# One decoder layer on one core: other filler products in the opening, and another order of two small loads

### Which function is being tuned?

```python
h = rms_norm(x, norm1_g[l])
proj = h @ w_in[l]
(nq, nkc, nvc, nks, nvs, nkw, nvw, ngate, gq, gk, gv, glr, gr) = jnp.split(proj, split_points, axis=-1)
nsa_out = nsa_mixer(...)
gla_out = gla_mixer(...)
x = x + jnp.concatenate([nsa_out, gla_out], axis=-1) @ w_out[l]
x = x + moe_ffn(rms_norm(x, norm2_g[l]), ...)
```

### Which lines change?

A region `warm` of 128x128 is cleared by VectorE as its first instruction. On TensorE the ten turns of the identity go. In their place stand six ordinary 128-column products of that region with itself into bank 7. Then TensorE waits for the identity and for norm1's row, turns the row, and does two more such products; only then come x's turns. After the second turn of each half block, and after each block, one product of 64 columns of the region is put in, six in all. In ScalarE's queue the low-rank columns go first and norm1's row second; the columns count on `w_low` now (`glrw` goes). The lower half of the first slice is split into two DMAs, on `w_low` and `w_mid`; L1498 starts with the first of them and the low-rank columns (`w_low` at 32) and waits for `w_mid` ahead of its third piece.

```diff
+        warm = at("warm", [P, P], F32, a_at)
...
                 if i == 0:
-                    sp.dma_start(dst[:, 0:4, :], src[:, 0:4, :]).then_inc(s["w_low"], 16)
+                    sp.dma_start(dst[:, 0:2, :], src[:, 0:2, :]).then_inc(s["w_low"], 16)
+                    sp.dma_start(dst[:, 2:4, :], src[:, 2:4, :]).then_inc(s["w_mid"], 16)
...
+            act.dma_start(front_slot(0)[:, :, 280:280 + RANK], split_k(w_in[0])[:, :, GLR_AT:GLR_AT + RANK])\
+                .then_inc(s["w_low"], 16)
             act.dma_start(grows[:], norm1_g[0].rearrange("(k p) -> k p", p=P)).then_inc(s["grows1"], 16)
-            act.dma_start(front_slot(0)[:, :, 280:280 + RANK], split_k(w_in[0])[:, :, GLR_AT:GLR_AT + RANK])\
-                .then_inc(s["glrw"], 16)
...
+            link(V.memset(warm[:], 0.0))
             dve.wait_ge(s["g1_full"], 1)
...
+            def idle_product(n=P):
+                mm(banks[7][:, 0:n], warm[:], warm[:, 0:n], start=True, stop=True)
+
+            pe.wait_ge(s["dve"], 1)
+            for n in range(6):
+                idle_product()
             pe.wait_ge(s["const"], 2)
-            for n in range(10):
-                tp(banks[7][:, 0:P], ident[:], ident[:])
+            pe.wait_ge(s["grows1"], 16)
+            tp(banks[4][:, 0:DK], grows[:], ident[0:DK, 0:DK]).then_inc(s["g1_full"], 1)
+            idle_product()
+            idle_product()
             for ti in range(NT):
                 pe.wait_ge(s[f"xin{ti}"], 16)
                 for half in range(2):
                     for k in range(4):
                         c = 4 * half + k
                         last = tp(banks[2 * ti + half][:, k * P:(k + 1) * P], xr[:, ti, c * P:(c + 1) * P], ident[:])
+                        if k == 1:
+                            idle_product(CAP)
                     last.then_inc(s["xt_full"], 1)
-                if ti == 0:
-                    pe.wait_ge(s["grows1"], 16)
-                    tp(banks[4][:, 0:DK], grows[:], ident[0:DK, 0:DK]).then_inc(s["g1_full"], 1)
+                    idle_product(CAP)
...
-            pe.wait_ge(s["glrw"], 16)
             pe.wait_ge(s["g1t"], 1)
...
-                    pe.wait_ge(s["w_low"], 16)
+                    pe.wait_ge(s["w_low"], 32)
...
+                        if (half, ti, k) == (0, 0, 2):
+                            pe.wait_ge(s["w_mid"], 16)
```

More of the change, by code:

```diff
@@ L266, in decoder_layer @@
         s = {n: ctx.enter_context(nc.semaphore("s_" + n)) for n in (
-            "xin0 xin1 w_low grows1 grows g1_full g1t xt_full xt ms_x rsx proj_full proj small const act dve rope sin "
-            "late rows_full tables glrw glrt_full glrt decay_full absz loga bexp dec qd qdt_full qdt at_full ats "
+            "xin0 xin1 w_low w_mid grows1 grows g1_full g1t xt_full xt ms_x rsx proj_full proj small const act dve rope sin "
+            "late rows_full tables glrt_full glrt decay_full absz loga bexp dec qd qdt_full qdt at_full ats "
             "u_full sta sgr grg o_full gsq glaout kx_full kx post_full post tb h_full sigh hid ht_full hidt "
```

### What does the profiler show before the change?

How to read it: one execution, slowest core, us unless ns; L and a number is a source line. 1 busy time by engine, 2 the same in 40 slices (tenths; PEclk the granted TensorE clock), 3 DMA queues, 4 the chain that set the end, 5 groups by cost and what they waited for, 6 DMA issues and landing times.

```text
span 1056.8 us, 12109 instructions
## 1 busy us (share of the span) xinstructions
PE 1015.2 (96%) x4965; PEld 409.4 (39%) x4965; DVE 311.4 (29%) x711; ACT 167.2 (16%) x324; POOL 15.8 (1%) x42
## 2 busy tenths in 40 slices
PE   9999999999999999999999999999999999999998
PEld 6555654333333333333233333333333333333333
DVE  1666675222212222222222222222112221222222
ACT  2433422111101111111011001111111110111111
POOL 4100000000000000000000000000000000000000
PEclk9999999999999999999999999999999999999999
DMA  9992599999999999999999999999999999999997
GB/s 293 361 381 85 215 368 378 419 426 432 431 430 429 433 433 426 433 433 433 432 429 433 434 432 429 432 434 432 429 434 433 430 429 431 431 432 429 422 424 288
DMA packets 37187, 426.37 MB, mean 403 GB/s; under 512 B 3927, under 2 KB 12207, under 8 KB 20513
## 3 DMA queue, kind: packets, MB, share of 16 engines
q1 hardware_dynamic: 35120, 424.52, 95.8%
q0 software_dynamic: 704, 1.04, 0.5%
q10 hardware_dynamic: 1328, 0.33, 0.1%
HBM read 424.83 MB, written 1.05 MB: 403 GB/s over the span
## 4 chain that ended last, share of the span: by engine, by line
PE 66%; DMA 30%; DVE 2%; issue 1%; ACT 0%; SPq 0%; DVEq 0%
PE bank L1859 26%; DMA pair<-in_w_down 26%; PE bank L1871 15%; PE bank L1426 5%; DMA pair<-in_w_gate_up 4%; PE bank L1893 4%; PE bank L1835 3%; PE bank L1701 2%; PE bank L1885 2%; PE bank L1843 1%; PE bank L1878 1%; PE bank L1498 1%; PE bank L2095 1%; PE bank L1458 1%; PE bank L1485 1%; PE bank L1468 1%
## 5 line engine op out<-in xcount | busy, mean ns | idle before, releaser
L1859 PE MATMUL bank<-pair,xs 128*64 128x512 f32 x2032 | 446.3, 594 | 20.3 <-DMA pair<-in_w_gate_up 19.2
L1859 PEld LDWEIGHTS bank<-pair,xs 128*64 128x64 f32 x2032 | 142.2, 137 | 319.1 <-issue 286.0
L1871 PE MATMUL bank<-pair,sig 128*64 128x512 f32 x960 | 212.4, 594 | 13.3 <-DMA pair<-in_w_down 13.3
L1319 DVE COPY gu<-bank 128x512 f32<-128x512 f32 x32 | 36.3, 1134 | 413.9 <-PE bank L1859 413.9
L1871 PEld LDWEIGHTS bank<-pair,sig 128*64 128x64 f32 x960 | 72.4, 137 | 149.1 <-issue 143.7
L794 ACT COPY gu<-bank 128x512 f32<-128x512 f32 x32 | 36.2, 1133 | 457.7 <-PE bank L1859 457.7
L903 DVE TENSOR_TENSOR xs<-bank,gt 128x512 f32<-128x512 f32 x31 | 21.4, 691 | 220.5 <-PE bank L1843 220.5
L1426 PE MATMUL bank<-stage,xt 128*128 128x512 f32 x160 | 72.2, 598 | 0.0
L1893 PE MATMUL bank<-ys,pgt 64*128 64x512 f32 x248 | 61.6, 615 | 0.0
L1835 PE MATMUL bank<-xr,onehot 128*64 128x512 f32 x248 | 58.5, 592 | 0.0
L799 ACT COPY ys<-bank 128x512 f32<-128x512 f32 x31 | 18.1, 585 | 206.4 <-PE bank L1871 206.4
(11 more groups left out here) (338 smaller groups left out, 524.9 us busy)
## 6 DMA issues: line engine op xcount, KB each, us to landing
pair<-in_w_gate_up SPq DMA_DIRECT2D x51, 4096.0 KB, 40.9
pair<-in_w_down SPq DMA_DIRECT2D x24, 4096.0 KB, 38.9
pair<-in_w_gate_up SPq DMA_DIRECT2D x20, 2048.0 KB, 12.8
pair<-in_w_down SPq DMA_DIRECT2D x18, 1024.0 KB, 12.2
stage<-in_w_in SPq DMA_DIRECT2D x5, 2048.0 KB, 19.0
pair<-in_w_down SPq DMA_DIRECT2D x4, 2048.0 KB, 31.0
pair<-in_w_gate_up SPq DMA_DIRECT2D x8, 1024.0 KB, 7.6
stage<-in_w_out SPq DMA_DIRECT2D x2, 2048.0 KB, 13.4
```

Of the source, the lines that this page charges most:

```text
L1319: V.tensor_copy(gu[:, 1, :].rearrange("p (i q) -> p q i", i=FQ), up_banks[1][:].rearrange("p (q i) -> p q i", i=FQ)).then_inc(s["gu_lo"], 1)
L1859: last = mm(up_banks[a][b * CAP:(b + 1) * CAP, :].rearrange("p (q i) -> p q i", i=FQ), xs[:, k, :], cols[:, b], start=k == 0, stop=k == DK ...
L1871: last = mm(down_bank[b * CAP:(b + 1) * CAP, :], actf[:, kk % FQ, kk // FQ, :], row[:, 512 * b:512 * (b + 1)], start=kk == 0, stop=kk == D ...
```

### How fast was the old version?

| | us |
|---|---|
| median of 3 runs | 1060.52 |
| lowest, highest | 1058.54, 1060.62 |
| span of the profiled execution, first to last instruction | 1056.8 |
| TensorE busy in that span | 1015.2 (96%) |
| VectorE, ScalarE, GpSimd busy | 311.4, 167.2, 15.8 |
| transfers | 426.37 MB, mean 403 GB/s |

### What did the forecast say?

TensorE alone was taken to bound the first 45 us, its delay carried 1:1 to the end. Span 1056.8 + 1.2 (first slice ending at 18.7 instead of 17.5) + 3.7 (median above span) = 1061.7 us, range 1057.8 to 1064.0.

### Did it help?

New time over old: 1.0027, so close to no change.

| | us |
|---|---|
| before, median of 8 runs | 1059.07 (1058.54 to 1060.62) |
| changed, median of 8 runs | 1062.34 (1060.28 to 1064.63) |
| ratio, 95% interval | 1.0027 (1.0016 to 1.0038) |
| span of the profiled execution | 1061.2, its run 1062.94 |

The change is slower by 0.27%, which is 2.9 us; the two medians differ by 3.3. The forecast was 1061.7, the time lies in its range and moved the way the sum said, but by more than the 0.2% under which I had put most of the chance, and by over twice the +1.2 us of the sum.

The account below looks back on a forecast made before the run.

Parts of the forecast that it names:

- the sum: TensorE's opening added up: row at 5.6, clock rise at 10.1, first slice ending at 18.7 instead of 17.5, so +1.2 us.
- The base: The time before, to which +1.2 was added: profiled span 1056.8 plus 3.7, the distance to the runs' median of 1060.52.
- The row's landing: Norm1's row, queued behind the low-rank columns in ScalarE's queue, lands at 5.2 to 6.1 us, taken as 5.6.
- The early row: Rival, chance 0.20: norm1's row lands at 3.2 to 3.9, L1498 ends at 15.6, -1.9 us, total 1058.6.
- what the prediction cited against its own forecast: Skill's rule that DMA engines alternate between queues packet by packet, so the row wouldn't sit out both halves of x.
- the row's place decides: ScalarE's load swap and norm1's turn ahead of x decide: x's turns start at 6.65 us instead of 4.36.
- The extra products: On TensorE, two of 128 columns after norm1's turn, 0.85 us, and six of 64 between x's turns, 1.28 (0.64 to 2.6).
- The block of turns and fillers: 16 turns of x plus the 64-column products on TensorE: 4.70 us at the lower clock, over at 10.7 with the rise.
- clock from the first burst, held across the stop: Rival, chance 0.15: the six products ahead of x raise the clock, L1498 ends at 16.5, -1.05 us, total 1059.5.
- 1:1 carry: A delay of TensorE's opening reaches the kernel's end in full, factor 1, with bounds 0.5 and 1.
- The slow drain: Rival, chance 0.20: the row lands at 7.4 behind slowly draining low-rank columns, +3.0 us, total 1063.5.
- a first turn of x after 7.4: Sign in the profile after: if TensorE's first turn of x comes later than 7.4 us, the row landed late behind slow low-rank columns.

Follow-up runs that it names:

- e4: The changed kernel with twelve instead of six products ahead of the wait for norm1's row; ratio 1.0023 to the kernel before.
- e7: The changed kernel without the two products behind the row's turn and the six between x's turns; ratio 0.9999 to the kernel before.
- e10: The changed kernel with twelve products ahead of the wait, and none behind the row's turn or between x's turns; ratio 0.9986 to the kernel before.
- e1: The changed kernel with ScalarE's two loads in their old order, norm1's row first and low-rank columns second; ratio 1.0005 to the kernel before.
- e2: The changed kernel, loads still swapped, but norm1's row turned between x's two blocks as before the change; ratio 1.0002 to the kernel before.
- e5: The changed kernel, loads still swapped, with norm1's row turned between x's blocks and no extra products once x has landed; ratio 0.9994 to the kernel before.
- e6: The changed kernel with 22 turns of the identity instead of the products ahead of the wait for norm1's row; ratio 1.0024 to the kernel before.
- e9: The kernel before with only its ten turns of the identity replaced by six products on a cleared region; ratio 0.9997 to the kernel before.
- e8: The changed kernel with seven products ahead of x, norm1's row turned between x's blocks, no products after x's landing; ratio 0.9979, median 1056.84.

### Why was the prediction right, and what was wrong in it?

*The time.* That 1061.7 came within 0.7 us of 1062.34 is in part luck: two errors cancel. The change was forecast at +1.2 and is 2.9 by the ratio. The base was 1.4 too high: 1060.52 is the median of three runs, that of eight is 1059.07. The 3.7 us that the sum added to the span held scatter as well. Wherever a run of the kernel before lists both, its time is 1.67 to 1.80 above its own span, so a span of 1056.8 is a run of about 1058.5, the lowest of the eight.

With the row turned ahead of x and late, four kernels make a square:

| ratio to before | wait left open | wait filled |
|---|---|---|
| products after the row | 1.0027, 1.0040 | 1.0023 (e4) |
| none after the row | 0.9999 (e7) | 0.9986 (e10) |

*The row's landing.* Right in mechanism and at the late end of its bounds: 6.08 and, the second time, about 5.7, where 5.2 to 6.1 was said and 5.6 taken. The early row (0.20) fell. It doesn't follow that what the prediction cited against its own forecast fell with it, the Trainium skill in "DMA: Bandwidth & Descriptors", section Queues, rings and completion order. A packet, as the Trainium skill uses the word there, is a group of descriptors ("≈9-17 descriptors typical"). What the profile counts as a packet here is a single piece: x's 1 MB is 256 of 4 KB, so a half of x is 8 on each of 16 engines. The low-rank columns went between the two halves, the row behind the second. Turns of that size could look like this, so the trace doesn't speak against the rule, other than the prediction has it, and doesn't show it either.

*That the row's place decides.* It doesn't by itself. e1 and e2 seemed to show it: load the row early, or turn it later, and the loss goes. But e7 and e10 keep both the late row and its place, and show no loss against before. The loss needs the late row in front of x and the products behind it together. By the profiles each of the two has a price of its own. Counted from the lean opening (e5, end 15.52), the products cost 1.5 us (e2, 17.05), the late row in front 3.3 (e7, 18.84, a late draw), and both together 4.2 and 4.4 (19.73 and 19.89). The kernel before lies 2.1 behind the lean opening, so what the change wins elsewhere pays for about one of the two, not for both. By the runs, both together cost 1.8 to 3.2 us more than the prices of e1 and e7 above e5 add up to. But each of these ratios is good to about 1 us, they are from different chips, and the profiles don't show it, so whether the two make each other dearer stays open.

*The extra products* are the term that was mis-sized. The text, and the section on the change, count six of 64 columns; they are eight, because the second line stands in the loop over halves. And each costs 0.32 us at the lower pace, not 0.214 (the chain's 8.04 and 8.79 pieces): eight make 2.6 us instead of 1.28. The upper bound of 2.6 held this for another reason. Taking all ten away is worth 3.0 to 4.3 us by the runs with the wait open (1.0027 and 1.0040 to 0.9999) and 3.9 with it filled; the ratios are from different chips, so the size is rough. The profiles give far less: the end of the slice moves by 0.9 to 1.0 (e7) and 1.4 (e4 to e10).

*A cost that the sum didn't have* is a candidate for part of that gap. The five kernels that keep the ten products (the changed one, e1, e2, e4, e6) have 12155 to 12180 instructions, the others at most 12140. These five have six profiles, and the 25th instruction packet stands in the traces of all of them but e1's, and in no other. It comes within the last 5.3 us in three of them. In the changed kernel's first profile and in e2's the last copy is then 5.2 us from the end, in e6's 3.8, in all others 3.4 to 3.5. In the other two it comes after the span, 1.8 and 2.2 us behind its end. The runs say the same: in the kernels without these products the time is 1.67 to 1.81 above the span in every one of 163 runs; in the five it is above 1.82 in 29 of 56, up to 3.42. So taking the products away also takes this packet away, and the square can't part the two. That the number of instructions calls the packet, and that the last store waits for it, is how I read it; no run varies it alone. By itself it isn't the loss: the runs of e1 and e2 show it too, and their ratios are within 0.6 us of before.

*The sum.* Forecast 18.7 for the slice's end by the starts of records, measured 19.56. The row's turn was 0.6 later (6.22 for 5.6), the two products behind it 0.14 longer, the slice 0.06. The block of turns and fillers took 4.12 for a forecast 4.07, but by two errors that cancel: fillers dearer and two more of them, and a clock that rose at 9.4 instead of 10.1 (the pieces from 9.53 on are half as long). In the second profile it rose near 10.3.

*The stop and the clock.* Filling the wait is worth 1.4 us by the runs with the products gone (0.9999 to 0.9986), 0.4 to 1.8 with them, and in each case the intervals overlap; in the profiles the rise moves from 12.0 to 6.8 and from 9.4 or 10.3 to 4.2. So the rival "clock from the first burst, held across the stop" fell: with the stop of over 2 us, the turns started at the lower pace in all three profiles. In e10 part of the gain over e7 is this.

*The 1:1 carry* held up to the experts: the opening is later by 2.07 and 2.23, the first expert's copy by 2.11 and 2.24 (180.61 and 180.74 for 178.50). From that copy to the last one it is 874.8 us in the first profile of the kernel before and 875.1 to 876.0 in all others but e2's: the first profile is the quickest there, and up to about 1 us of a difference between two profiles is no effect of the change. The runs moved by 2.9 and 4.2 us. Where the 0.9 and 2.0 beyond the opening come from isn't settled: the last store and the time outside the span are part of it, the scatter of the clock's rise may be another. The slow drain (0.20), which would have given 1063.5, wasn't what happened: the row landed before 6.3 both times. The sign that the prediction named for it, a first turn of x after 7.4, did show (7.41), but it misled: the row had landed at 6.08, and its turn and the two products took 1.2 us from 6.22 on instead of 1.05.

### What carries over to other kernels?

A filler has a price as soon as work stands ready behind it (the ten here 0.9 to 1.5 us in the profiles); price it at the engine's pace of that moment, count it in the loop where it really stands, and stop it when the data has landed. Put a wait in front of a long row of work only if what it waits for is early in its queue, and try to fill the wait if it can't be. Where the place of the clock's rise differs from run to run, judge by runs and use the profile for the mechanism. And look at the end of the trace too when an edit at the start changes the number of instructions.

### What did the runs show of the hardware that wasn't expected?

The granted clock can fall once more in mid-run. In e9's profile it is at the 1.2 GHz level from 161.5 to 164.8, behind small products of the router; stretches of 155 to 160.8 and 161.5 to 164.8:

```profile
155.00:160.80 5.80, 5.66 (x41) 4.30 (x40) 4.45 (x24) 2.30 (x4) 0.00 (x0) 1.00 0.94 357
161.50:164.80 3.30, 3.30 (x14) 1.40 (x12) 1.35 (x6) 0.47 (x2) 0.00 (x0) 0.50 0.91 382
```

e8's profile has it at the same place (0.58 over that stretch), and e2's from 893.6, after TensorE had been busy for 1.22 of 3.5 us. In e9 the first expert's copy comes as late as in before, 178.50, although the opening ended 1.1 us earlier; in e8 it comes 0.7 earlier (177.84), although the opening ended 1.8 earlier. One such fall takes back 1.1 us of what the opening won.

The end of the kernel isn't a constant either: it is 5.2 us from the last copy to the end in the changed kernel's first profile and in e2's, 3.4 in its second, and where it is 5.2 a packet of 16 KB of instructions lies within the last 4 us.
